# FFN blocks woven into the mixer steps of a hybrid decoder trunk, adaLN on VectorE, one weight ring

**Trace summary.** How to read it: one execution, slowest core, us unless ns; L and a number is a source line. 1 busy time by engine, 2 the same in 40 slices (tenths; PEclk the granted TensorE clock), 3 DMA queues, 4 the chain that set the end, 5 groups by cost and what they waited for, 6 DMA issues and landing times.

```text
span 3296.0 us, 64733 instructions; the slowest of 8 cores (3228.9 to 3296.0 us)
## 1 busy us (share of the span) xinstructions
PE 2551.5 (77%) x24615; PEld 1581.2 (48%) x24704; DVE 1390.3 (42%) x2879; ACT 1181.0 (36%) x2513; POOL 381.0 (12%) x730
## 2 busy tenths in 40 slices
PE   6876777677766399999788667766776647999997
...
GB/s 239 181 112 62 126 97 69 87 126 90 51 100 27 115 71 69 107 87 69 148 251 162 97 69 88 126 91 66 96 121 83 62 112 36 76 65 75 93 86 82
DMA packets 178893, 327.16 MB, mean 99 GB/s; under 512 B 15008, under 2 KB 78112, under 8 KB 172448
## 3 DMA queue, kind: packets, MB, share of 16 engines
q0 software_dynamic: 103680, 186.69, 37.1%
q1 hardware_dynamic: 74912, 136.33, 13.1%
...
## 4 chain that ended last, share of the span: by engine, by line
PE 60%; DMA 14%; DVE 9%; issue 9%; ACT 7%; SPq 0%; DVEq 0%; POOL 0%; ACTq 0%; POOLq 0%
PE PS L768 17%; PE PS L406 10%; PE PS L783 8%; DMA wbf<-w_in 6%; PE PS L729 4%; PE PS L378 4%; DMA BIG<-ada_w 4%; PE PS L746 2%; DMA wbf<-wd 2%; PE PS L395 1%; DMA outT<-NST 1%; PE PS L711 1%; PE PS L563 1%; PE PS L553 1%; DMA BIG<-xmid 1%
## 5 line engine op out<-in xcount | busy, mean ns | idle before, releaser
L768 PE MATMUL PS<-BIG,wbf 128*128 128x512 bf16 x2757 | 611.8, 382 | 20.2 <-ACT BIG L1171 11.6
L406 PE MATMUL PS<-HBF,wbf 128*128 128x256 bf16 x3456 | 461.0, 290 | 70.6 <-DMA wbf<-w_in 56.9
L768 PEld LDWEIGHTS PS<-BIG,wbf 128*128 128x128 bf16 x2816 | 276.3, 98 | 353.8 <-issue 26.9
L1679 POOL DMA_DIRECT2D wbf<-w_in x432 | 228.1, 529 | 1659.9 <-PE PS L406 1588.2
L406 PEld LDWEIGHTS PS<-HBF,wbf 128*128 128x128 bf16 x3456 | 339.2, 103 | 157.3 <-issue 95.0
L1611 DVE TENSOR_TENSOR BIG<-BIG,PS 128x512 bf16<-128x512 f32 x176 | 120.4, 687 | 473.0 <-PE PS L768 452.4
L783 PE MATMUL PS<-BIG,wbf 128*128 128x512 bf16 x1378 | 304.6, 379 | 16.0 <-DMA wbf<-wd 7.7
L1184 ACT ACTIVATE BIG<-PS 128x512 f32<-128x512 f32 x176 | 105.1, 597 | 481.8 <-PE PS L768 481.7
L783 PEld LDWEIGHTS PS<-BIG,wbf 128*128 128x128 bf16 x1408 | 137.0, 98 | 182.2 <-issue 19.1
L378 PE MATMUL PS<-BIG,CSI 128*1 128x512 f32 x384 | 175.6, 612 | 56.5 <-DMA BIG<-ada_w 56.2
L729 PE MATMUL PS<-YAB,WOUT 128*128 128x256 bf16 x640 | 118.7, 330 | 77.8 <-DVE YCC L1575 41.3
...
## 6 DMA issues: line engine op xcount, KB each, us to landing
wbf<-w_in POOLq DMA_DIRECT2D x432, 256.0 KB, 6.2
BIG<-ada_w SPq DMA_DIRECT2D x48, 1024.0 KB, 8.7
wbf<-wg POOLq DMA_DIRECT2D x88, 256.0 KB, 4.2
wbf<-wu POOLq DMA_DIRECT2D x88, 256.0 KB, 5.0
xmid<-XO SPq DMA_DIRECT2D x16, 1024.0 KB, 4.9
...
wbf<-wd POOLq DMA_DIRECT2D x64, 256.0 KB, 4.7
XN<-xT SPq DMA_DIRECT2D x8, 1024.0 KB, 5.6
```

The costliest lines, as they stand in the source:

```text
L406: last = pe.matmul(bk, WBF[n % NWB][:, k, :], HBF[:, k, :], start=k == 0, stop=k == 7)
L768: last = pe.matmul(pb(3 * g + v % 3), WBF[n % NWB][:, k, :], H2[:, k, ts], start=k == 0, stop=k == 7)
L1679: pool.dma_start(out=dst, in_=src).then_inc(*ld_w[n % NWB].up(n))
```

**Timings so far.**

| What | us |
|---|---|
| median of 3 runs | 3291.59 |
| lowest and highest run | 3278.96, 3405.01 |
| profiled execution, span of the slowest core (4) | 3296.0 |
| span of the fastest core (7) in that execution | 3228.9 |
| TensorE busy in it | 2551.5 (77%) |
| VectorE, ScalarE, GpSimd busy | 1390.3, 1181.0, 381.0 |

**Computes.**

```python
for l in range(DEPTH):
    mod = (cs @ ada_w[l] + ada_b[l])[:, None, :]          # cs = silu(c); ada_w is 1024 x 6144
    sh1, sc1, g1, sh2, sc2, g2 = jnp.split(mod, 6, axis=-1)
    h = rmsnorm(x, norm1_g[l]) * (1.0 + sc1) + sh1
    p = h @ w_in[l]                                       # 1024 x 3456
    ya, yb, yc = rglru_mixer(...), hgrn2_mixer(...), rwkv7_mixer(...)
    y = jnp.concatenate([ya, yb, yc], axis=-1) * mix_beta[l]
    x = x + g1 * (y @ w_out[l])                           # 1024 x 1024
    h = rmsnorm(x, norm2_g[l]) * (1.0 + sc2) + sh2
    x = x + g2 * ((silu(h @ w_gate) * (h @ w_up)) @ w_down)   # 1024 x 2816, twice, and back
return rmsnorm(x, final_g)
```

**Change tried.** The mixer blocks of both layers become one sequence of 16 steps, and three more steps finish the rest. Step s runs the mixer of block s, scan and output of block s-1, the second norm (`h2`) of block s-2, and half of an FFN block of 512 tokens: gate and up (`gu`) in phase 1, down (`dh`) in phase 2. An FFN block takes two steps, one for each half of the 2816 inner columns (22 weight chunks of gate and up, 11 of down); down is added to XF twice. Layer 1's first mixer block follows layer 0's last one; x of layer 0 is stored as xend and read by layer 1 eight steps later. The last norm of a pair of blocks (`fin`) runs in the steps after it. To make room, FFN tiles get their own space, while mixer tiles of the two phases share theirs (RX, RY, RT), the scan uses two PSUM banks instead of four, gate and up one bank each instead of three, and AR, BH, KH, VB, GAM are single.

adaLN runs on VectorE: 48 products per layer of a [128, 1024] piece of the transposed ada_w with silu(c) on all partitions, with the sum along the row taken in the same instruction (`ada_group`). 16 of the 96 come before the first step, the others in steps 0 to 2.

All weights come as chunks through one ring of 12 slots in the order in which TensorE uses them (`weight_stream`). On the first use GpSimd casts a chunk from fp32, as before, and SP stores the slot's bf16 copy to DRAM (wbf16); each later use is a plain bf16 load by SP. w_out is in the ring too. ScalarE's queue now issues the loads of XN and XO and the store of xmid; SP keeps weights, ada_w, XF, xend and the output.

Sigmoids are written as tanh or as exp and ln, so that phase 1 uses tanh and SiLU, and phase 2 exp and ln. The last wait ahead of an instruction is put onto the instruction itself (`Held`).

The diff, cut to its core:

```diff
...
+NM = DFF // 128
+HM = NM // 2
+NDS = HM
 NCK = 27
-NWB = 6
-NM = DFF // 128
+C_OUT, C_GU, C_D = NCK, NCK + 8, NCK + 8 + 2 * NM
+NCHUNK = C_D + 2 * NDS
+NWB = 12
+NAB = 5
+STORE_LAG = 6
...
+    def on(self, ins):
+        if self.held is not None:
+            ins._wait_ge(*self.held)
+            self.held = None
+        return ins
...
-TICKS = {"ab": 14, "ci": 17, "scan": 52, "norm": 11, "a2": 10, "b2": 25, "cp": 6, "out": 14,
-         "n2": 44, "gu": 2 * NM, "d": 16, "fin": 32}
+TICKS = {"ab": 14, "ci": 17, "scan": 47, "h2": 9, "gu": 4 * HM, "fin": 8,
+         "a2": 10, "b2": 28, "cp": 6, "out": 22, "norm": 11, "dh": 24}
+WINDOW = {"h2": (0.0, 0.1), "gu": (0.06, 1.0), "fin": (0.0, 0.45), "norm": (0.0, 0.5), "cp": (0.0, 0.3),
+          "out": (0.08, 1.0), "a2": (0.0, 0.7)}
+ADA_GROUPS = {(0, 1): 16, (0, 2): 8, (1, 1): 16, (1, 2): 8, (2, 1): 20, (2, 2): 12}
...
-
+PAIRS = ((9, 10), (3, 4), (5, 0), (1, 2), (6, 7), (8,))
+OUT_PROJ = {10: (0, 1), 11: (2, 3), 13: (4, 5), 14: (6, 7)}
+D_PART = ((0, 4), (4, 8), (8, 11))
...
+def plan(s, ph):
+
+    out = {}
+    if ph == 1:
+        if s < NS:
+            out["ab"] = out["ci"] = (s,)
+        if 1 <= s <= NS:
+            out["scan"] = (s - 1,)
+        if 2 <= s <= NS + 1:
+            out["h2"] = (s - 2,)
+        if 3 <= s <= NS + 2:
+            out["gu"] = ((s - 3) // 2, (s - 3) % 2)
+        if s % 2 and s >= NQ + 5 and s <= NS + 1:
+            out["fin"] = ((s - 5) // 2,)
+    else:
+        if s < NS:
+            out["a2"] = out["b2"] = out["cp"] = (s,)
+        if 1 <= s <= NS:
+            out["out"] = (s - 1,)
+        if s + 1 < NS:
+            out["norm"] = (s + 1,)
+        if 3 <= s <= NS + 2:
+            out["dh"] = ((s - 3) // 2, (s - 3) % 2)
+    if (s, ph) in ADA_GROUPS:
+        out["ada"] = (s, ph)
+    return out
+
...
+def weight_stream():
+
+    stream = []
+    for s in range(NS + 3):
+        for ph in (1, 2):
+            threads = plan(s, ph)
+            seen = dict.fromkeys(threads, 0)
...
+                        stream.append((s, ph, q // (NQ // L), C_D + hf * NDS + j, ("dh", q, hf, j)))
+    return stream
+
+
+STREAM = weight_stream()
+NO = {key: n for n, (_, _, _, _, key) in enumerate(STREAM)}
+FIRST = {}
...
+                for k in range(8):
+                    y = YAB[v][:, k, :] if k < 5 else YCC[:, k - 5, :]
+                    last = pe.matmul(pb(4 + f // 2 % 2, TB, f % 2 * TB), WBF[n % NWB][:, k, :], y, start=k == 0, stop=k == 7)
+                last.then_inc(*o_pe.up(s, f))
+            if t in (15, 16, 18, 19):
+                i = {15: 0, 16: 1, 18: 2, 19: 3}[t]
+                pe.wait_ge(*n_act.of("sq2", s, i))
+                if i == 0 and s + 1 < NS:
...
+    def pe_gu(pe, q, hf):
+        for i in range(HM):
+            m = hf * HM + i
+            for g, name in enumerate("gu"):
+                n = NO["gu", q, m, g]
+                if i:
+                    pe.wait_ge(*(f_dve.of("a", q, m - 1) if g else f_act.of(q, m - 1)))
+                elif g == 0:
+                    pe.wait_ge(*n_act.of("h2", 2 * q + 1, 7))
+                    if hf or q:
+                        pe.wait_ge(*f_dve.of("d", *((q, 0) if hf else (q - 1, 1)), 7))
+                    if q > NQ // L and not hf:
+                        pe.wait_ge(*z_act.of("ln", q - 1))
+                pe.wait_ge(*loaded(n))
+                for k in range(8):
+                    last = pe.matmul(pb(6 + g), WBF[n % NWB][:, k, :], H2[:, q % 2, k, :], start=k == 0, stop=k == 7)
+                    if k == 3:
+                        yield
+                last.then_inc(*f_pe.up(name, q, m))
...
+    def pe_dh(pe, q, hf):
         for f in range(8):
-            if f >= 4:
-                pe.wait_ge(*o_dve.of(s, f // 2 * 2 - 3))
-            for k in range(8):
-                y = YAB[v][:, k, :] if k < 5 else YCC[:, k - 5, :]
-                last = pe.matmul(pb(6 + f // 2 % 2, TB, f % 2 * TB), WOUT[:, k, f * 128:f * 128 + 128], y, start=k == 0, stop=k == 7)
-            last.then_inc(*o_pe.up(s, f))
-            if f in (3, 5, 7):
+            for part, (m0, m1) in enumerate(D_PART):
+                if f == part == 0:
+                    pe.wait_ge(*f_dve.of("a", q, hf * HM + HM - 1))
+                if f >= 2 and part == 0:
+                    pe.wait_ge(*f_dve.of("d", q, hf, f - 2))
+                for m in range(m0, m1):
+                    j, r = divmod(f * HM + m, 8)
+                    n = NO["dh", q, hf, j]
+                    if r == 0:
+                        pe.wait_ge(*loaded(n))
+                    last = pe.matmul(pb(6 + f % 2), WBF[n % NWB][:, r, :], ACTT[:, m, :], start=m == 0, stop=m == HM - 1)
+                last.then_inc(*f_pe.up("d", q, hf, f, part))
...
+    def act_h2(act, b):
+        l = b // NTB
+        act.wait_ge(*o_dve.of(b, 7))
+        act.dma_start(out=xblk(mid_d[l], b), in_=XO[:]).then_inc(*st_x.up(b))
+        if b >= 4:
+            act.wait_ge(*f_pe.of("u", b // 2 - 2, NM - 1))
+        for j in range(9):
+            if j:
+                act.wait_ge(*n_dve.of("ffn", b, j - 1))
+                act.activation(H2[:, b // 2 % 2, j - 1, b % 2 * TB:b % 2 * TB + TB], NST[(j - 1) % 3][:], AF.Identity,
+                               bias=MOD[l][:, 23 + j:24 + j]).then_inc(*n_act.up("h2", b, j - 1))
+            if j == 8 and b + 1 < NS:
+                act.wait_ge(*st_x.of(b))
...
-        act.wait_ge(*b_act.of("sf2", s))
+        act.wait_ge(*b_act.of("f2", s))
+        act.activation(flat(KG), flat(E), AF.Exp, scale=-1.0).then_inc(*b_act.up("ef", s))
+        yield
+        act.wait_ge(*b_act.of("ef", s))
+        act.activation(flat(E), flat(KG), AF.Ln, bias=one_c).then_inc(*b_act.up("l1", s))
+        yield
+        act.wait_ge(*b_act.of("l1", s))
+        act.activation(flat(E), flat(E), AF.Exp, scale=-1.0).then_inc(*b_act.up("sf", s))
+        yield
+        act.wait_ge(*b_dve.of("kg", s))
         for hp in range(3):
-            last = act.activation(E[:, hp, :], E[:, hp, :], AF.Ln, bias=DER[:, 2 + hp:3 + hp], scale=DER[:, 5 + hp:6 + hp])
...
+    def ada_group(dve, n):
+        l, j = divmod(n, 48)
+        dve.wait_ge(*ld_ada[n % NAB].of(n))
+        w = AW[n % NAB]
+        dve.scalar_tensor_tensor(w, w, 1.0, CB, ALU.mult, ALU.mult, accum_out=MODR[l][:, j:j + 1]).then_inc(*ada_dve.up("g", n))
...
+    def free_slot(eng, n):
+        if n >= NWB:
+            eng.wait_ge(*consumed(n - NWB))
+            if first_use(n - NWB):
+                eng.wait_ge(*st_w[n % NWB].of(n - NWB))
...
+        for n, (s, ph, l, c, key) in enumerate(STREAM):
+            if first_use(n):
+                free_slot(pool, n)
+                pool.dma_start(out=WBF[n % NWB][:], in_=wts_d[l, c]).then_inc(*ld_cast[n % NWB].up(n))
...
+        def store_first(n):
+            if n >= 0 and first_use(n):
+                sp.wait_ge(*loaded(n))
+                sp.dma_start(out=wbf_d[STREAM[n][2], STREAM[n][3]], in_=WBF[n % NWB][:]).then_inc(*st_w[n % NWB].up(n))
...
+        def x_traffic(s, i):
+
+            q = (s - 3) // 2
+            if s % 2 == 0 or s < 3 or s > NS + 1:
+                return
+            if q and 17 <= i < 41 and (i - 17) % 3 == 0:
+                f = (i - 17) // 3
+                if q <= NQ // L:
+                    sp.wait_ge(*f_dve.of("d", q - 1, 1, f))
+                    sp.dma_start(out=xpair(end_d[0], q - 1, f), in_=XF[:, f, :]).then_inc(*st_xf.up(q - 1, f))
+                else:
+                    sp.wait_ge(*z_dve.of("out", q - 1, f))
+                    sp.dma_start(out=xpair(outT_d, q - 1, f), in_=XF[:, f, :]).then_inc(*st_xf.up(q - 1, f))
+            if 41 <= i < 49:
+                f = i - 41
+                if f == 0:
+                    if q:
+                        sp.wait_ge(*st_xf.of(q - 1, 7))
+                    else:
+                        sp.wait_ge(*ada_dve.of("mod", 1, 8))
+                    sp.wait_ge(*st_x.of(2 * q + 1))
+                sp.dma_start(out=XF[:, f, :], in_=xpair(mid_d[q // (NQ // L)], q, f)).then_inc(*ld_xf.up(q, f))
+        sp.dma_start(out=CB, in_=crow_d).then_inc(*ld_crow.up())
...
+            for ph in (1, 2):
+                count = sum(1 for x in STREAM if x[:2] == (s, ph))
+                groups = ADA_GROUPS.get((s, ph), 0)
+                given = 0
+                for i in range(max(count, 49)):
+                    while given < groups and given * count <= i * groups:
+                        ada_load()
+                        given += 1
+                    if ph == 1:
+                        x_traffic(s, i)
+                    if i < count:
+                        if not first_use(n):
+                            free_slot(sp, n)
+                            first = FIRST[STREAM[n][2], STREAM[n][3]]
+                            sp.wait_ge(*st_w[first % NWB].of(first))
+                            sp.dma_start(out=WBF[n % NWB][:], in_=wbf_d[STREAM[n][2], STREAM[n][3]]).then_inc(*ld_w[n % NWB].up(n))
```

(71 more changed lines are left out.)

1347 lines of the change are left out of this document (605 added, 742 removed).

**Effect.** Run time went down by 16.0%.

The changed kernel takes 2768.6 us (median) against 3291.7, a ratio of 0.840 with a 95% interval of 0.836 to 0.844. The forecast was 2665 us (2480 to 2900): the sign and the range hold, and the likeliest time was 104 us too low. The profiled execution has a span of 2766.6 us, so its parts can be set beside the terms of the sum as they are.

What follows compares the result with a forecast made beforehand. The old kernel's mixer steps left TensorE idle 30.4 us each in chains between engines, no engine full. Start, steps 0 to 2, first uses and tail (702 us) plus 13 merged steps of T = 151 gave 2665 us (2480 to 2900).

Steps and rivals of the forecast that it cites:

- Phase 1, TensorE bounds it: Projections, scan, gate and up in a merged step: TensorE work of 89.1 us bounds it, 94.5 with waits.
- The first uses: Steps 3, 4, 8, 11 and 12, where weights are cast and stored: 6 us more each, 30 (0 to 100).
- I price both at nothing under that cover, 5 us a step without it: SP's ordered waits and ScalarE's wait for the store of x cost nothing, given the ring's 26 us of cover.
- Phase 2 of 56.7: HGRN2 and output chain of a merged step: 47.4 us, 4.0 for a longer chain, 5.3 of FFN work not hidden.
- Neither bounds: In a merged step of 151 us, VectorE at 90 and ScalarE at some 74 do not set the time.
- Step 1 of 115 and step 2 of 128: Steps carrying adaLN on VectorE: 115 instead of 110.5 us, and 128 against the step's 111.7.
- rival (e): adaLN's VectorE sum form at half rate, 2.4 us: start and steps 0 to 2 cost 90 to 110 more; chance 0.02.
- Waits on the instructions, taken as nothing: Holding waits on instructions gains between nothing and the 9% of the chain called issue; taken as 0.
- (a): Only TensorE's work is left, fillers hiding all waits: a merged step of 137 us, 2483 in all; chance 0.17.
- (b): Nothing overlaps and the FFN is simply added: a merged step of 172 us, 2938 in all; chance 0.16.
- Table loads (c): SiLU and tanh might not share a ScalarE table set: 22 more loads, 28 us a step, 2847 in all; chance 0.03.
- The ordered ring (d): SP's ordered weight ring leaves little in flight, making the kernel slower than before: 204 us a step, 3354; chance 0.04.

Runs made afterwards that it cites:

- Run 1: The changed kernel with the FFN's part of each phase put behind the mixer's on every engine: 3027.6 us, 0.919 of before.
- Run 10: run 2 with ScalarE's wait for an x block's store, and the next load, moved behind most of the projections' evacuations in phase 1: 2663.1 us.
- run 2: The changed kernel with the next block's norm moved from the first half of phase 2 to its window 0.3 to 0.9, `a2` to 0.75: 2700.8 us.
- run 7: The changed kernel with adaLN's last 80 products cut to 128 columns times zero and their loads left out: 2695.5 us.
- Run 3: run 2 with the down projection also put into the first 0.6 of phase 2: 2697.8 us.
- runs 6 and 11: 6: the changed kernel without loads of adaLN's last 80 groups, 2722.2 us; 11: Run 10 with adaLN loads of steps 1 and 2 issued by GpSimd, 2648.4 us.
- run 9: The changed kernel with every wait an instruction of its own again: 2804.1 us.
- run 8: The changed kernel with six weight ring slots instead of twelve and stores three chunks behind instead of six: 2851.0 us.

**Why the prediction was right, and where it failed.**

**Phase 1, TensorE bounds it: right.** Forecast 94.5, measured 90.7 and 94.4 in alternate steps, TensorE 87 us busy at a clock of 0.98. Run 1 shows what the cover is worth.

**The first uses: of the right size, in part by another mechanism.** The 30 us were priced as casts that crowd the DMA engines. The extra in phases 1 of steps 3, 8 and 11 was about 6, 8 and 8 us against steady ones of the same kind, and none in 4 and 12. In step 11 TensorE does wait for weights, 9.2 us on core 7. In step 8 of the slowest core it waits 10.2 us for ScalarE, which stood at its store of x; the store took 23.6 us where 7.5 is usual. "I price both at nothing under that cover, 5 us a step without it" was the step that failed here: the ring covers weights, but not evacuations of projections that stand behind a wait on ScalarE. Run 10 shows it: 38 us on top of run 2, whose order had made this wait longer; in the changed kernel's own order TensorE waits 0.8 to 10.2 us for it, by core, in step 8.

**Phase 2 of 56.7: mis-sized, by 6 us in each of 13 steps.** Without any FFN it takes 54.8 and 55.2 us in steps 1 and 2 of run 7, where the longer HGRN2 chain alone had brought me to 51.4, and the FFN adds 7 where I had 5.3. What failed is "Neither bounds": it rested on VectorE's 90 us of 151, a mean. In the first half of phase 2 VectorE is full and in the second TensorE is, so TensorE's 17.9 us of idle time lay where its fillers weren't, and the norm's work stood in VectorE's line ahead of what TensorE waits for. Run 2 moves the norm (and stretches `a2` a little) and gives 55.9, close to the forecast. It shortens phase 2 of steps 1 and 2 as well, from 57.7 and 58.0 to 50.0 and 52.4, so the norm's place costs without an FFN too. Run 3, which also moves the fillers forward, gains nothing more: the norm's place is shown as the cause, the fillers' place is not. The Trainium skill, in Perfetto Trace Analysis, section Identifying the Most-Contended Engine, tells to work first on the engine with the highest occupancy, TensorE being judged by its useful work and its weight loads; with VectorE at 57% of the span and weight loads at 52% it points to VectorE. The trace agrees for the first half of phase 2; in phase 1 VectorE is busy 49 of 94 us and TensorE 87. The Trainium skill, in the section Optimization Strategy of the same page, says that the most-contended engine can change over time and that interleaving such stretches may help; run 1, which takes the interleaving away and is 259 us slower, bears it out.

**Step 1 of 115 and step 2 of 128: failed.** Two errors. The 29 and 38 us of adaLN products were set beside the step's length as if VectorE's idle time would take them in; they, and the waits that their loads bring to SP, cost 17 us in step 1 and 31 in step 2 (run 7), besides 24 in step 0. And I had looked at what SP's waits for x, stores and slots could hold back, but not at its waits for adaLN's slots, which stand in the same queue ahead of the weights (runs 6 and 11); so the sign "waits for weights in steps 0, 3, 4, 8, 11, 12 alone" failed in step 2, with 11.9 us. The four terms named for step 0 add up to 115 and not to 122, and adaLN's 40 of them was worth 24. The base was short by 12 us in step 1: its phase 2 takes 54.8 us in run 7 without any FFN, and its phase 1 67.5, where the steady step of before had 47.4 and 63.0.

**The product's price: right.** 1.19 us estimated, 1.22 measured, so rival (e) falls, though its sign, steps 1 and 2 far above 130, came by the other causes. That the price came right is in part luck: it was taken because two rows lie on one line, which two points always do, and the rows are of two operations. The Trainium skill, in Vector Engine (DVE) Microarchitecture Reference, section Points that are easy to get wrong, says that such a form with two sources that aren't bf16 halves its throughput; 1024 columns in 1.22 us and 128 in 0.28 give 1.04 ns a column, near the 0.92 between the two forms of 256 and 768 columns in the earlier trace rows and not twice it, so the measurement speaks against it.

**Waits on the instructions, taken as nothing: mis-sized**, by 36 us (run 9), and inside the bounds that I had given. Most of the gain is in phase 1, where TensorE is the bound, and little in phase 2.

**The rivals.** (a) at T = 137 and (b) at 172: a steady step takes 154, and run 1 shows what (b) would have been: 174 us a step, 3028 us in all. Table loads (c): 39 in 19 steps, none between SiLU and tanh. The ordered ring (d): no steady step waits for weights, with six slots by 1 us at most (run 8); its mechanism was real, but in steps 1 and 2 and for adaLN.
